# Strassen's seven products for an FFN up projection, with unrolled weight blocks, a two-feature down projection and an out projection in four spans

## The edit

- Up projection, features 1 to 21: the 2x2 block product (weight halves `ua`, `ub` by two halves of the contraction, times activations by two halves of the tokens) is computed by Strassen's scheme in Winograd's form: 7 products of 4 contraction blocks by 3 matmuls by 2 chunks of 258 columns, in place of 8. Feature 0 is computed in the plain way, in chunks of 258.
- GpSimd forms four weight sums per feature (`S1` to `S4`); GpSimd and VectorE form four activation sums once, each for half of the tokens. ScalarE takes over the high part of the weights, and copies three intermediate sums of each feature out of PSUM; VectorE adds the rest.
- Split weight blocks go through a ring of four, unrolled.
- Down projection: after every second feature the down projection of two features, in 16 units of 12 matmuls of 258 columns, each unit added to `resT` by VectorE. The last two features' is in four spans of 256 columns, with the second layer norm beside it.
- Out projection and first layer norm: four spans of 256 columns in place of 384, 392 and 256.

```diff
-                for k in range(nk):
-                    for w, a in ((w_hi, hi), (w_hi, lo), (w_lo, hi)):
-                        for c in range(NCH):
-                            last = nc.tensor.matmul(proj_ps[half][:, c, 0:CH], w[:, half, k], a[:, k, c * CH:(c + 1) * CH], ...)
+            def product(p, name, role, opens_):
+                at, (hi, lo), bank = Q[p, name] % 4, acts_of(name), acc(role, p)
+                pe.wait_ge(w_s, Q[p, name] + 1)
+                for k in range(HK):
+                    for w, a in ((wq_hi, hi), (wq_hi, lo), (wq_lo, hi)):
+                        for c in range(2):
+                            last = nc.tensor.matmul(bank[:, c], w[:, at, k], a[:, k, c * QC:(c + 1) * QC],
+                                                    start=opens_ and k == 0 and w is wq_hi and a is hi, stop=k == HK - 1 and w is wq_lo,
+                                                    skip_group_check=not opens_)
+                last.then_inc(u_pm, 1)
+            def down_block(p, j):
...
+                for m in (2 * j, 2 * j + 1):
+                    for h in range(2):
+                        unit = 16 * (p // 2 - 1) + 2 * m + h
+                        if m:
+                            pe.wait_ge(d_ev, unit - 1)
...
+                        bank = acc("ad"[h], p)
+                        for k in range(2):
+                            for w, n in ((hi, 0), (hi, 1), (lo, 0)):
+                                for c in range(2):
+                                    last = nc.tensor.matmul(bank[:, c], w[:, k, cols], g_buf[:, k, n, at_:at_ + QC], ...)
+                        last.then_inc(d_pm, 1)
+            for p in range(1, FT):
...
+                product(p, "A11", "X", True)
+                product(p, "A12", "a", True)
+                pe.wait_ge(a_sn, 3 * (p - 1) + 1)
+                pe.wait_ge(t_s, 1)
+                product(p, "S2", "X", False)
+                pe.wait_ge(t_s, 2)
+                product(p, "S1", "c", True)
...
+                pe.wait_ge(a_sn, 3 * (p - 1) + 2)
+                pe.wait_ge(t_s, 3)
+                product(p, "S3", "X", False)
+                if p % 2 == 0:
+                    pe.wait_ge(u_l, p)
+                    for j in range(4):
+                        down_block(p, j)
+                    pe.wait_ge(d_ev, 8 * p)
+                if p < FT - 1:
+                    if p > 1:
+                        pe.wait_ge(v_g, p)
+                    product(p, "S4", "d", True)
+                pe.wait_ge(a_sn, 3 * (p - 1) + 3)
+                pe.wait_ge(t_s, 4)
+                product(p, "A22", "X", False)
```

GpSimd's activation sums, then the weight sums of each feature; VectorE's evictions of a down unit, and of the last span by span:

```diff
+            pool.wait_ge(o_pm, NJ * KT)
+            pool.wait_ge(n_lo, LASTC * KT)
+            t1, t2, t3 = [t_raw[:, n, :, 0:QP] for n in range(3)]
+            mix(1, t1, *b12, ALU.add)
+            mix(2, t2, *b22, ALU.add)
+            mix(3, t3, t2, t1, ALU.subtract)
+            mix(4, t1, t1, b11[0], ALU.subtract)
+            mix(5, t1, t1, b11[1], ALU.subtract)
+            mix(6, t2, t2, t1, ALU.subtract)
+            mix(7, t4, b21[0], t2, ALU.subtract)
+            mix(8, t4, t4, b21[1], ALU.add)
...
+                G.tensor_tensor(s_blocks[:, 0], a21, a22, ALU.add).then_inc(s_sum, 1)
+                G.tensor_tensor(s_blocks[:, 1], s_blocks[:, 0], a11, ALU.subtract).then_inc(s_sum, 1)
+                G.tensor_tensor(a21, a11, a21, ALU.subtract).then_inc(s_sum, 1)
+                G.tensor_tensor(a12, a12, s_blocks[:, 1], ALU.subtract).then_inc(s_sum, 1)
...
+                        dve.wait_ge(d_pm, 16 * (p // 2 - 1) + 2 * m + h + 1)
+                        V.scalar_tensor_tensor(out=res[:, 2 * h:2 * h + 2, 0:QP], in0=bank[:, :, 0:QP], scalar=modT[:, 5 * KT + m, 0:1], ...)
+                        V.tensor_tensor(smp[:, 2 * h:2 * h + 2], smp[:, 2 * h:2 * h + 2], bank[:, :, QP:QC], ALU.add).then_inc(d_ev, 1)
...
+            for j in range(1, NJ):
                 for m in range(KT):
-                    down_add(c, m)
+                    down_last(j, m)
+                    if m % 2 == 1 and (m - 1) // 2 < len(ROWS_AT[j]):
+                        norm2(ROWS_AT[j][(m - 1) // 2])
+                    elif m % 2 == 0 and m and (m - 1) // 2 < len(ROWS_AT[j]):
+                        scale2(ROWS_AT[j][(m - 1) // 2])
```

More of the change, by code:

```diff
@@ new lines, in products @@
+        def products(p):
+            tail = ("S4", "S3") if p == FT - 1 else ("S3", *(("D0", "D1", "D2", "D3") if p % 2 == 0 else ()), "S4")
+            return ("A11", "A12", "S2", "S1", *tail, "A22")
+        Q, DONE = {}, {}
+        n_u = n_d = 0
+        for p in range(1, FT + 1):
+            for name in products(p) if p < FT else ("D0", "D1", "D2", "D3"):
+                Q[p, name] = len(Q)
+                if name[0] == "D":
+                    n_d += 1
+                    DONE[p, name] = 4 * n_d
+                else:
+                    n_u += 1
+                    DONE[p, name] = 4 + n_u
@@ new lines, in d_loads, with d_loaded, acts_of @@
+        def d_loads(p, j):
+            return 16 if p == FT and j >= 2 else 16 * (2 * (p // 2 - 1) + j // 2 + 1)
+        def d_loaded(p, j):
+            return d_wl[j if p == FT else j % 2]
+        def acts_of(name):
+            first, second = slice(0, HK), slice(HK, KT)
+            if name in ("S1", "S2", "S3"):
+                n = int(name[1]) - 1
+                return t_hi[:, n], t_lo[:, n]
+            k, t = {"A11": (first, 0), "A12": (second, 0), "S4": (second, HT), "A22": (first, HT)}[name]
+            return acts_hi[:, k, t:t + HT], acts_lo[:, k, t:t + HT]
@@ new lines, in _ @@
+            sub(1, "A11")
+            sub(1, "A12")
+            t_sub(1, 1)
+            sub(1, "S2")
+            t_sub(2, 0)
+            sub(1, "S1")
+            conv(0)
+            t_sub(3, 2)
+            dve.wait_ge(t_c, 4)
+            V.tensor_tensor(acts_lo[:, 0:HK, HT:TOK], t4_raw, acts_hi[:, 0:HK, HT:TOK].bitcast(F32), ALU.subtract).then_inc(t_s, 1)
+            for p in range(1, FT):
+                ahead(p, "A11")
+                first_half(p)
+                ahead(p, "A12")
+                gate(p - 1)
+                ahead(p, "S2")
+                second_half(p, "S1", "c")
+                ahead(p, "S1")
+                if p == FT - 1:
+                    second_half(p, "S4", "d")
+                    ahead(p, "S4")
+                    conv(p)
+                    other_half(p)
+                    ahead(p, "S3")
+                else:
+                    other_half(p)
+                    ahead(p, "S3")
+                    if p % 2 == 0:
+                        for j in range(4):
+                            down_add(p, j)
+                            ahead(p, "D%d" % j)
+                    second_half(p, "S4", "d")
+                    ahead(p, "S4")
+                    conv(p)
+                ahead(p, "A22")
@@ new lines, in _, with first_out @@
+            for tt in TILES[LASTC]:
+                root1(AT[tt])
+            def first_out(half, j):
+                bank = ps[:, (A0_BANK, B0_BANK)[half][j], 0:QC]
+                if (half, j) in P0_AT:
+                    act.wait_ge(p0_m, P0_AT[half, j])
+                else:
+                    act.wait_ge(u_pm, 2 * half + 2)
+                A.activation((u_a[:], ub0)[half][:, j * QC:(j + 1) * QC], bank, ACT.Copy).then_inc(p0_c, 1)
+            for f in range(KT):
+                h2_evict(LASTC, f)
@@ new lines, in freed, with cast @@
+            def freed(p, name):
+                n = Q[p, name]
+                if n < 4:
+                    act.wait_ge(u_pm, n + 1)
+                    return
+                old = BY_Q[n - 4]
+                act.wait_ge(d_pm if old[1][0] == "D" else u_pm, DONE[old])
+            def cast(p, name):
+                freed(p, name)
+                if name[0] == "A":
+                    act.wait_ge(u_wl[p % 2], 32 * ((p + 1) // 2))
+                elif name[0] == "S":
+                    act.wait_ge(s_sum, 4 * (p - 1) + int(name[1]))
+                else:
+                    act.wait_ge(d_loaded(p, int(name[1])), d_loads(p, int(name[1])))
+                A.activation(wq_hi[:, Q[p, name] % 4], raw_of(p, name), ACT.Copy).then_inc(w_c, 1)
@@ new lines, in ahead, with t_cast, snap @@
+            def ahead(p, name):
+                if x_at(p, name):
+                    cast(*x_at(p, name))
+            def t_cast(t):
+                act.wait_ge(t_p, 12)
+                act.wait_ge(t_v, (6, 6, 3)[t])
+                A.activation(t_hi[:, t], t_raw[:, t], ACT.Copy).then_inc(t_c, 1)
+            def snap(p, n):
+                done = DONE[p, ("A11", "S2", "S3")[n]]
+                if n == 0 and p >= 2:
+                    act.wait_ge(v_c, 4 * (p - 2) + 1)
+                if n == 1:
+                    act.wait_ge(u_d, 3 * p)
+                    act.wait_ge(u_k, p)
+                if n == 2:
+                    act.wait_ge(v_g, p)
+                act.wait_ge(u_pm, done)
```

(53 more changed lines are left out.)

708 lines of the change are left out of this document (421 added, 287 removed).

## The program it belongs to

```python
mix = jnp.concatenate([fox, sb, lru], axis=-1) @ w_out
x = layer_norm(DN_ALPHA * x + g1 * mix, ln1_g, ln1_b)
h2 = x * (1 + sc2) + sh2
ua, ub = jnp.split(h2 @ w_up, 2, axis=-1)
uc, ffn_conv_new = causal_dwconv(ua, ffn_conv_prev, w_ffn_conv, b_ffn_conv)
ffn = (jax.nn.gelu(uc) * ub) @ w_down
x = layer_norm(DN_ALPHA * x + g2 * ffn, ln2_g, ln2_b)
```

## Baseline

| what | value |
|---|---|
| time, median of 3 runs | 1518.0 us (1515.83 to 1527.72) |
| span of the profiled execution | 1522.4 us |
| TensorE busy | 1460.0 us (96%) |
| VectorE busy | 841.1 us (55%) |
| ScalarE busy | 403.6 us (27%) |
| GpSimd busy | 79.7 us (5%) |
| chain that ended last, TensorE | 78% of the span |
| of it at line 2217 (up and down projection in groups) | 44% |

### Its profile

How to read it: one execution, slowest core, us unless ns; L and a number is a source line. 1 busy time by engine, 2 the same in 40 slices (tenths; PEclk the granted TensorE clock), 3 DMA queues, 4 the chain that set the end, 5 groups by cost and what they waited for, 6 DMA issues and landing times.

```text
span 1522.4 us, 25633 instructions
## 1 busy us (share of the span) xinstructions
PE 1460.0 (96%) x9800; PEld 1308.3 (86%) x9800; DVE 841.1 (55%) x1322; ACT 403.6 (27%) x729; POOL 79.7 (5%) x111
## 2 busy tenths in 40 slices
PE   6999999999999999899899999999999999999996
PEld 3878877676567786799899999999999999999996
DVE  4316888894566666744554444444444445445566
ACT  2211444354454575524422200001000100010011
POOL 0333000000000000002300000000000000000013
PEclk8999999899999999999999999999999999999998
DMA  9875865555781114231111111111111111211122
GB/s 342 279 239 142 253 189 179 169 171 179 236 269 36 55 43 141 87 108 41 43 56 41 45 36 58 56 41 38 42 45 56 55 31 35 73 41 44 35 83 91
DMA packets 179295, 159.99 MB, mean 105 GB/s; under 512 B 12171, under 2 KB 158231, under 8 KB 179202
## 3 DMA queue, kind: packets, MB, share of 16 engines
q1 hardware_dynamic: 146596, 141.15, 29.5%
q10 hardware_dynamic: 30566, 17.50, 3.9%
q0 software_dynamic: 2048, 0.20, 0.2%
HBM read 142.25 MB, written 13.79 MB: 102 GB/s over the span
## 4 chain that ended last, share of the span: by engine, by line
PE 78%; DVE 10%; issue 4%; ACT 3%; SPq 2%; DMA 1%; ACTq 0%; POOL 0%; DVEq 0%
PE ps L2217 44%; PE ps L1963 11%; PE ps L2166 6%; PE ps L2332 2%; PE ps L2024 2%; PE ps L2064 2%; PE ps L2046 2%; DVE k_page L876 2%; DVE pr L945 1%; PE ps L2078 1%; PE ps L1886 1%; PE ps L2266 1%; DMA w_ada<-in_w_ada 1%; SPq L623 1%; PE ps L2225 1%
## 5 line engine op out<-in xcount | busy, mean ns | idle before, releaser
L2217 PE MATMUL ps<-acts_lo,w_hi 128*128 128x344 f32 x1008 | 213.9, 320 | 0.0
L2217 PE MATMUL ps<-acts_hi,w_hi 128*128 128x344 f32 x1008 | 213.8, 320 | 0.0
L2217 PE MATMUL ps<-acts_hi,w_lo 128*128 128x344 f32 x1008 | 212.8, 319 | 0.0
L1963 PE MATMUL ps<-acts_hi,w_hi 128*128 128x344 f32 (+1 forms) x552 | 183.6, 333 | 2.2 <-DVE w_lo L831 1.2
L1183 DVE CAST w_hi<-w_raw 128x1024 fp32r<-128x1024 f32 x72 | 50.5, 702 | 239.0 <-PE ps L2217 226.8
L1963 PE MATMUL ps<-acts_lo,w_hi 128*128 128x344 f32 (+1 forms) x552 | 176.8, 320 | 0.0
L1963 PE MATMUL ps<-acts_hi,w_lo 128*128 128x344 f32 (+1 forms) x552 | 176.8, 320 | 0.0
L2217 PEld LDWEIGHTS ps<-acts_lo,w_hi 128*128 128x128 f32 x1008 | 170.6, 189 | 0.0
L2217 PEld LDWEIGHTS ps<-acts_hi,w_hi 128*128 128x128 f32 x1008 | 169.7, 188 | 0.0
L2217 PEld LDWEIGHTS ps<-acts_hi,w_lo 128*128 128x128 f32 x1008 | 167.9, 188 | 0.0
L1853 ACT ACTIVATE ffn_cols<-ps 128x10 f32 x22 | 3.9, 179 | 447.4 <-PE ps L2217 447.3
(11 more groups left out here) (335 smaller groups left out, 2411.2 us busy)
## 6 DMA issues: line engine op xcount, KB each, us to landing
w_ada<-in_w_ada SPq DMA_DIRECT2D x12, 2048.0 KB, 8.9
w_raw<-in_w_up SPq DMA_DIRECT2D x44, 512.0 KB, 3.8
k_page<-in_cache_fox_k SPq DMA_DIRECT2D x64, 192.0 KB, 3.1
k_page<-in_cache_sb_k SPq DMA_DIRECT2D x64, 192.0 KB, 3.0
k_page<-in_cache_fox_v SPq DMA_DIRECT2D x64, 192.0 KB, 2.8
k_page<-in_cache_sb_v SPq DMA_DIRECT2D x64, 192.0 KB, 3.6
w_raw<-in_w_in ACTq DMA_DIRECT2D x15, 512.0 KB, 5.8
w_raw<-in_w_down SPq DMA_DIRECT2D x16, 384.0 KB, 3.4
```

What stands on the lines that cost most here:

```text
L1963: last = nc.tensor.matmul(bank[0:cols, 0:CH], w[:, n % 2, k, 0:cols], a[:, k, c * CH:(c + 1) * CH], start=k == 0 and w is w_hi and a is ac ...
L2217: last = nc.tensor.matmul(proj_ps[half][:, c, 0:CH], w[:, half, k], a[:, k, c * CH:(c + 1) * CH], start=k == 0 and w is w_hi and a is hi, ...
```

## Forecast, written ahead of the run

TensorE was taken to bound the kernel; -55 (up projection) + 3 (down projection) + 1 (out projection) + 11 (down-block waits) + 8 (start) + 8 (tail) = -24 us gave 1494 us, 1476 to 1515 in 8 of 10 cases.

## Timing with the edit

New time over old: 1.014, so slower.

The changed kernel takes 1544.3 us (median of 4 runs, 1536.97 to 1548.39) against 1520.0 us of the kernel before: 1.014 times its time, with an interval of 1.009 to 1.019. It is slower by about 24 us, where 24 us less were forecast.

What follows compares the result with a forecast made beforehand.

Steps and rivals of the forecast that it cites:

- the 1 us booked for the out projection: Out projection ahead of the FFN: narrower chunks were to cost about 1 us.
- Time goes nearly by columns: Up projection, features 1 to 21: 22.7 us before, 20.1 after, so 2.6 off each, 55 us over 21 features.
- The narrower down projection: Down projection: 96 x 0.120 against 72 x 0.158 per feature, costing about 3 us over 22 features.
- After each down block TensorE waits for the last addition: Behind each of ten down blocks: TensorE waits about 0.9 us and the handover for the last unit, 11 us in all.
- The ring of weight blocks should keep up: Features' up projection: VectorE's work per pair of features, about 46 us, stays under TensorE's 63, so weights arrive in time.
- The first Strassen feature waits some 10 us: Start of the FFN: GpSimd's eight sums take 24 us; with casts and splits a 10 us wait, 2 perhaps returned, 8 net.
- In the tail TensorE has 31 us of work, VectorE nearly 50: After the last up projection: two features' 31 us on TensorE, nearly 50 on VectorE; about 8 us more exposed than before.
- the 3.4 that were booked: Tail: VectorE's time for each of nine tiles, about 3.4 us, within its nearly 50 us.
- The way in which it would be slower: Each feature: copies and splits through in-order ScalarE and VectorE hold TensorE 2 us more, about 1535 us; little weight, slower 0.09.

## Afterwards

### Why the prediction was wrong

The main cause of the slowdown is the tail. The kernel before had five features' down projection left there, this one two, and the stretch from the last up projection to the end was 84.1 us before and 84.5 us after. The 34.1 us of matmuls that moved into the middle were paid there and not returned here. The saving of the middle, 22.7 us, is less than that, and the start of the FFN took another 9.4.

Forecast and result lie 48 us apart: 26.5 of them are the tail (8 more forecast, 34.5 measured), 10.9 the start with the waits behind it (8 forecast, 18.9 measured), 8.7 the features (41 less forecast, 32.3 measured). The other 2.3 stand between the 1 us booked for the out projection and the 3.3 of the stage ahead of the FFN. That stage ends anywhere within 8 us from one trace to the next, so they show nothing.

**Time goes nearly by columns, so a feature gives 2.6 us, 55 in all.** Right in mechanism, a little high. Seven products of 24 matmuls took 20.4 us against 22.7, 2.3 per feature, 48 in all, since a matmul of 258 columns took 0.1215 us and not 0.120. The narrower down projection cost 6.4 us over its 20 features, where 3 were forecast for 22. So the features return 48.5 - 6.4, less 9.1 us of waits for the down blocks' last additions, 9.5 at the first feature and 0.75 at the last: the 22.7 measured. The out projection of the kernel before took 0.1185 us per matmul of 256 columns. With 256 columns per chunk a matmul of these products took 0.1203, so of the 3.0 ns between 0.1185 and 0.1215 the two columns are 1.2; the other 1.8 are not explained.

**After each down block TensorE waits for the last addition, 11 us in all.** Right: ten waits of 0.91 us. Exchanging the halves of each unit, so that the next product's bank is freed one unit earlier, took 11.8 us away.

**The ring of weight blocks should keep up, since VectorE's work per pair of features, 46 us, is less than TensorE's 63.** Right: VectorE was busy 45.3 us of the 65.0 that a pair took, and behind feature 1 no up projection waited for weights or copies, but for 0.75 us at the last one.

**The first Strassen feature waits some 10 us for the activation sums, casts and splits, of which 2 come back.** The step that failed is that GpSimd's sums were booked only as a delay of their own results. They also held up VectorE, which in that stretch does the layer norm, the splits and its half of the sums. Start and first feature together lost 18.9 us (9.4, and 9.5 in waits and lower clock behind the first product), where 8 were forecast. Without GpSimd's half of the sums, VectorE's work untouched, the start shortened by 9.2 us; without any sums by 11.2, to less than the kernel before's. A cast of 256 elements took 2.35 us beside GpSimd and 0.30 without. The Trainium skill, page "SBUF — State Buffer", section "Who interferes with whom", says that an instruction of VectorE with two inputs in SBUF contends with one of GpSimd that reads SBUF, and that a cast can enter a two-port mode, in which whichever of the two engines comes second fully blocks. The trace agrees in these 2.35 us. Moving all sums to VectorE changed nothing (the start took 37.4 us against 37.7), nor did cutting GpSimd's operations in four (38.8): many short waits replaced few long ones. The sums are not all of it. Without any of them the stretch from feature 1 to the first down block still lost 8.0 us, to ScalarE's first copy of the accumulator (2.2), to a split of weights on VectorE (2.5) and to the granted clock, 0.50 for 6.8 us.

**In the tail TensorE has 31 us of work, VectorE nearly 50, and about 8 more is exposed than before.** The step that failed is the 8: the tail lost 34.5. The 50 us of VectorE were near the mark for its own operations, but the forecast let them begin with the tail, and let them run without gaps. For 28.0 of the 84.5 us no tile's norm runs: a tile needs all eight down steps of its span, and ahead of that stand the last gating, the state rows and the samples. The samples' 48 matmuls of 8 columns, 8.4 us, were not in the sum at all: the new spans of 256 columns leave the samples out, and the change adds a pass for them. From the first tile on, VectorE and ScalarE hand each tile to and fro, 5.2 us each in place of the 3.4 that were booked, because VectorE works in order: of the two down additions per tile one fills 0.4 of ScalarE's 1.22 us, the other stands in the chain. Seven tiles on that chain took 42.8 us, the last two with the end 13.7. Three runs show that it is this chain and not TensorE. With five sixths of the last three spans' matmuls left out the tail was 2.4 us shorter. With the norm's gain moved to GpSimd it was 8.8 shorter. With the samples spread over the second span it was 10.1 shorter. The kernel before has the same chain, at the same 5.2 us a tile, but with 30 matmuls of 256 to 392 columns between one tile and the next, where the changed one has 12 of 256. So it hid behind TensorE's work until the last span: 49.5 us of TensorE, then four tiles, where the changed kernel has 28.0 us and then seven. No run left more than two features' down projection for the end, so what that would return is open.

**The granted clock.** The forecast left it out. TensorE waited 3.8 us for the last gating, to 1467.5 us, and the granted clock from 1465 to 1470 us was 0.59 on average, so mostly the lower of its two levels. It fell to 0.50 again during the samples' small matmuls and in the stretches of the tail in which TensorE waited for VectorE. Keeping TensorE busy over that one wait returned 4.3 us. In the rest of the tail the lower clock costs little, since VectorE sets the pace there; it shows in the eight transposes that the first tile of each later span waits for, 1.7 to 2.0 us against 0.87 at full clock. In the start, too, it fell behind TensorE's 4.2 us wait for the norm, to 0.50 for 6.7 us.

**The way in which it would be slower, as forecast,** was that copies and splits in order hold up TensorE by 2 us at each feature. They did so at feature 1 alone (2.2 and 4.1 us); the traces show it at no later one but the last (0.75). It was slower for other reasons.

Treating these causes together (the exchanged halves, the samples spread, the gain on GpSimd with an operation that does not wait for it, the matmuls that hold the clock, and GpSimd's sums in quarters, which gave nothing alone) gave 1511.6 us, 0.994 times the kernel before, with an interval of 0.992 to 0.996. That is 11 us below the kernel before as timed beside it (1522.2), a quarter of the 42 that the products save in matmuls (48.5 less 6.4). It does not show that the products pay by themselves: the kernel before has the same norm chain in its last span, and no run gave it the gain on GpSimd or the cheaper operation.

### What to carry to other kernels

When work is moved away from the end of a kernel, ask what it was hiding there. When the matmuls leave, a chain between two other engines that they covered comes to set the length of the tail. Book the end as a chain, tile by tile, with the wait for the other engine in each step and with everything that must be over before the first tile can start. And when GpSimd is given element-wise work beside a busy VectorE, book its time on VectorE as well, unless VectorE's operations there are of a kind that a trace shows unhindered beside it, such as the norm's statistics here. Casts, operations on two tensors in SBUF and the scaling of 1024 elements by a per-partition scalar were all held up.

### What the runs showed of the hardware

- A VectorE product of 128x1 elements took 0.16 us alone and up to 1.91 beside GpSimd as an operation on two tensors in SBUF, and never more than 0.216 with the second operand given as a per-partition scalar. The statistics and the additions that read PSUM kept their 0.68 and 0.40 us beside GpSimd. The rule that two inputs in SBUF contend with GpSimd (the Trainium skill, page "SBUF — State Buffer", section "Who interferes with whom") so holds down to one element per partition.
- A per-partition scalar as second operand does not protect a long operation: the scaling of 1024 elements by `ln_st` took 2.12 and 1.86 us beside GpSimd's sums and 0.81 without them.
- 48 matmuls of 8 columns, each behind a load of weights of its own, took 8.4 us, 175 ns each, while the granted clock was 0.50 for most of them; with the clock held up at the front they took 6.2.
- Fifteen traces of kernels with all but the same instructions up to the FFN reached it between 732.4 and 740.6 us, and the changed kernel's first trace at 742.7. The stages behind it repeat far better, so an edit worth 5 us is read from its stage and not from the median.
